# Block products that close with token block 0 first, gate rows turned by TensorE, identity products in waits, and time steps with 32 standing columns

## The chip, the core and the metric

The kernel runs as one program on one core of a Trainium2 chip. The metric is device time in microseconds (us), the median of three runs. A core has TensorE (PE: products into the eight banks of PSUM, and transposes), VectorE (DVE), ScalarE (ACT: functions, with tables that are loaded when the function changes), GpSimd (POOL) and SyncE (SP), which here issues nearly all weight transfers. The engines run on their own and wait for one another through semaphores; each engine takes its instructions in the order of the program.

## What is computed

Two layers over 256 tokens of width 1024, all in float32. Every sub-layer is an RMSNorm, a shift and scale from the conditioning vector c (adaLN), the sub-layer itself, a second RMSNorm, a gate from c, and a residual addition.

```python
# layer 0: pooling mixer and S5 state space, then a dense SwiGLU
# layer 1: Mamba-2 SSD mixer, then a top-2-of-8 expert SwiGLU
def _modulate(x, g, shift, scale):
    return _rmsnorm(x, g) * (1.0 + scale) + shift
def _swiglu(h, w_gate, w_up, w_down):
    return (jax.nn.silu(h @ w_gate) * (h @ w_up)) @ w_down
...
def _mamba2_mixer(h, w_in, conv_w, conv_b, dt_bias, a_log, d_skip, norm_g, w_out):
    proj = h @ w_in                                   # z, xbc, dt_raw
    xbc = jax.nn.silu(causal_depthwise_conv(xbc) + conv_b)
    dt = jax.nn.softplus(dt_raw + dt_bias)            # the time steps, 32 heads
    a = -jnp.exp(a_log)
    y = _ssd_scan(xs, dt, a, bm, cm) + d_skip[:, None] * xs
    y = _rmsnorm(y * jax.nn.silu(z), norm_g)
    return y @ w_out
# after every sub-layer: x = x + gate * _rmsnorm(y, norm_g)
```

## The kernel before

**Stages.** In this order the program runs: adaLN rows and the S5 mixer (up to about 170 us of the profile), the dense SwiGLU with its down projection (170 to 400), the input projection and convolution of the SSD mixer (410 to 535), its scan (535 to 622), its output projection (625 to 675), the router (678 to 700), and eight experts one after the other (701 to 1537). Nothing schedules the work: the order on each engine is the order in which the code of its block is written, and all waits are written out.

**Block products.** The two projections back to width 1024 (`group_products`, n = 2 for the dense SwiGLU and n = 3 for the SSD mixer) are split 2 x 2, over token blocks of 128 and over halves of 512 columns, and done with seven products instead of eight from sums of the operands. Each product has a bank of PSUM. In the last group the products end in the order `CLOSING`, and VectorE puts the four parts of the result together as they end (`residual_of_sums`, `add_part`). Parts 0 and 1 are the halves of token block 0, parts 2 and 3 those of block 1. As soon as a part is whole, ScalarE squares and sums it (`sum_squares`), in the order `OUT_ORDER`, and VectorE multiplies it with the gate row (`scale_part`). The two sums of a block are added (`sum_squared`), ScalarE takes the root, and VectorE finishes the block (`finish`: reciprocal, then x = x + part x reciprocal). In the old order both blocks are whole only near the end: `finish(0)` stands behind the sums of block 1.

**What follows a closing.** For n = 2, TensorE does the product of adaLN row 22 (`ada_mm`), ScalarE copies it (`ada`, behind `sum_squares` in its order), TensorE turns it into columns (`ada_turn`) and does row 23; then it transposes the normalised x (`turn_x`) and starts the input projection of the SSD mixer, 32 blocks of 128 columns (`xbc`, n = 0 to 31). For n = 3, it transposes block 0 of x, does the thin products of the router's bias (`rw`, 8 columns), then two identity products, transposes block 1, and goes on with the router. An identity product (`stay_warm`) writes a result that nobody reads.

**Gate rows.** The gate of a sub-layer is made as columns, `gg[128, 8]` (`gate_cols`), and is needed as a row over all partitions. ScalarE's queue stores it to memory with 8 numbers of a partition side by side (`save_gate`), and a second transfer spreads it over the partitions (`spread_gate`). The row therefore lies in an order in which VectorE reads every eighth number.

**Time steps.** After block n = 0 of `xbc`, TensorE multiplies the 256 tokens with the 32 columns `dtw`: for each of two token blocks eight products, the tokens standing and 32 columns moving. VectorE and ScalarE make dt and dt x a from them ahead of the first convolution. TensorE needs the result behind block n = 4, and block n needs the convolution of block n - 4, since the blocks go through four banks.

**Weights.** SyncE loads weights into a ring of seven slots, and the experts' weights in pieces of 1 MB into 21 places, each when TensorE has freed it (`tile_used`) or, for the first, when the stage that used the place is over (`x_ready`, `sq_done`).

## Time and profile before

| | us |
|---|---|
| median of three runs (lowest, highest) | 1552.44 (1551.18, 1552.77) |
| the profiled execution, its own time | 1553.03 |
| its span | 1551.2 |
| TensorE busy | 1490.8 (96%) |
| VectorE, ScalarE, GpSimd busy | 484.8, 214.5, 82.9 |
| share of TensorE in the chain that ended last | 88% |
| expert products, lines 2086 and 2125, share of that chain | 29% and 15% |
| mean memory traffic | 317 GB/s |

The busy time of an engine counts its instructions from start to end; products overlap in TensorE, so that a busy TensorE may still run slowly. PEclk is the granted clock as a share of 2.4 GHz: 0.50 is 1.2 GHz. A wait costs time only where nothing else keeps the end waiting, so each place has to be read for itself. Some records of products are missing from the trace, so counts are sometimes a little low.

### The profile page before, as it was taken

The page shows a single profiled execution, that of the slowest core. Times are in us where ns is not written, and L with a number is a line of the kernel's source. Part 1 is how long each engine was busy: PE and PEld are TensorE (multiplying, and loading weights), DVE is VectorE, ACT ScalarE, POOL GpSimd, SP SyncE. Part 2 cuts the span into 40 slices and gives each one's busy share as a digit, 9 for nine tenths or more (in the row PEclk, how much of TensorE's full clock was granted, in tenths as well). Part 3 has the DMA queues.
Part 4 walks back from the last instruction along what each step waited for, and adds up shares of the span by engine and source line. Part 5 has one row for each costly group of instructions (what it writes and reads, how often), then busy time and mean ns, then how long its engine had stood idle before and what let it go on. Part 6 is the DMA issues. An engine that isn't in the chain of part 4 may idle for free.

```text
span 1551.2 us, 23446 instructions
## 1 busy us (share of the span) xinstructions
PE 1490.8 (96%) x10011; PEld 855.9 (55%) x10012; DVE 484.8 (31%) x996; ACT 214.5 (14%) x414; POOL 82.9 (5%) x105
## 2 busy tenths in 40 slices
PE   7999999999999999989998799999999999999997
PEld 6645788864688765463433333443456734567533
DVE  6792444446555556662020110010110010200202
ACT  3332200000321154220000000000000010000001
POOL 5260000000000022000000000000000000000000
PEclk9999999999999999989999999999999999999999
DMA  9678668784345425758999999989999999999995
GB/s 336 234 271 291 223 253 305 256 308 167 109 180 215 169 69 212 283 217 330 408 412 407 410 412 409 404 282 409 409 411 407 408 413 408 410 410 404 411 398 206
DMA packets 160939, 491.41 MB, mean 317 GB/s; under 512 B 16368, under 2 KB 19376, under 8 KB 148528
## 3 DMA queue, kind: packets, MB, share of 16 engines
q1 hardware_dynamic: 153024, 482.52, 80.5%
q10 hardware_dynamic: 7792, 7.14, 1.5%
q8 instruction: 90, 1.47, 0.4%
q14 instruction: 33, 0.27, 0.0%
HBM read 488.54 MB, written 1.09 MB: 316 GB/s over the span
## 4 chain that ended last, share of the span: by engine, by line
PE 88%; DMA 4%; DVE 4%; issue 2%; SPq 1%; ACT 0%; POOL 0%; DVEq 0%
PE bank L2086 29%; PE bank L1578 23%; PE bank L2125 15%; PE bank L1825 7%; PE bank L1930 4%; DMA arena<-in_moe_w_down 2%; PE bank L2049 2%; PE bank L2078 2%; DMA ring<-in_mix_w_in 1%; PE bank L2106 1%; PE bank L1945 1%; PE bank L1592 1%; PE bank L1603 1%; DMA ring<-in_ada_w 1%; SPq L488 1%
## 5 line engine op out<-in xcount | busy, mean ns | idle before, releaser
L2086 PE MATMUL bank<-ring,arena 128*32 128x256 f32 (+2 forms) x3336 | 391.2, 449 | 14.6 <-issue 11.3
L2086 PEld LDWEIGHTS bank<-ring,arena 128*32 128x32 f32 (+1 forms) x3336 | 169.1, 122 | 219.3 <-issue 159.9
L1578 PE MATMUL bank<-arena,ring 128*128 128x256 f32 x1264 | 283.3, 383 | 2.5 <-PE bank L1578 1.5
L1578 PEld LDWEIGHTS bank<-arena,ring 128*128 128x128 f32 x1264 | 239.2, 192 | 36.8 <-issue 3.4
L1503 DVE TENSOR_TENSOR arena<-arena,bank 128x512 f32<-128x512 f32 (+2 forms) x42 | 24.3, 597 | 559.9 <-PE bank L2086 511.0
L2125 PE MATMUL bank<-arena 128*32 128x256 f32 (+1 forms) x1368 | 161.2, 458 | 2.2 <-DMA arena<-in_moe_w_down 2.2
L2125 PEld LDWEIGHTS bank<-arena 128*32 128x32 f32 (+1 forms) x1368 | 63.3, 120 | 91.4 <-issue 68.8
L940 ACT ACTIVATE arena<-bank 128x512 f32<-128x512 f32 (+2 forms) x42 | 21.0, 525 | 614.5 <-PE bank L2106 521.4
L2125 PE MATMUL bank<-ring,arena 128*32 128x256 f32 (+1 forms) x760 | 90.7, 458 | 2.2 <-DMA ring<-in_moe_w_down 2.2
L2086 PE MATMUL bank<-arena 128*32 128x256 f32 (+1 forms) x760 | 91.9, 458 | 0.0
L1825 PE MATMUL bank<-arena 128*128 128x512 f32 x152 | 67.2, 592 | 0.0
L2086 PEld LDWEIGHTS bank<-arena 128*32 128x32 f32 (+1 forms) x760 | 35.4, 120 | 52.0 <-issue 41.7
L2125 PEld LDWEIGHTS bank<-ring,arena 128*32 128x32 f32 (+1 forms) x760 | 35.2, 120 | 50.9 <-issue 35.8
L1930 PE MATMUL bank<-ring,arena 128*128 128x512 f32 x128 | 57.7, 593 | 0.4 <-PE bank L1578 0.4
L996 DVE SCALAR_TENSOR_TENSOR arena<-ring,cT,arena 128x512 f32<-128x512 f32 x70 | 52.6, 751 | 2.1
L1825 PE MATMUL bank<-ring,arena 128*128 128x512 f32 x114 | 51.5, 594 | 1.0 <-DVE arena L1037 0.7
L1825 PEld LDWEIGHTS bank<-arena 128*128 128x128 f32 x152 | 28.9, 190 | 36.4 <-issue 36.4
L1488 DVE TENSOR_SCALAR arena<-bank,gs,mod 128x128 f32<-128x128 f32 x64 | 21.9, 406 | 81.4 <-PE bank L1578 81.4
L1517 DVE TENSOR_TENSOR arena<-arena,bank 128x512 f32<-128x512 f32 x32 | 21.9, 688 | 78.3 <-PE bank L2049 77.6
L1578 PE MATMUL bank<-ring,arena 128*128 128x512 f32 x96 | 42.2, 595 | 2.3 <-ACT arena L775 1.1
L609 POOL TENSOR_TENSOR arena<-arena,ring 128x512 f32<-128x512 f32 x31 | 39.4, 1293 | 53.3 <-DVE arena L1226 37.8
L1825 PEld LDWEIGHTS bank<-ring,arena 128*128 128x128 f32 x114 | 21.4, 190 | 28.0 <-issue 26.5
(322 smaller groups left out, 1206.4 us busy)
## 6 DMA issues: line engine op xcount, KB each, us to landing
ring<-in_moe_w_gate SPq DMA_DIRECT2D x96, 1024.0 KB, 19.7
ring<-in_moe_w_up SPq DMA_DIRECT2D x88, 1024.0 KB, 18.5
arena<-in_moe_w_down SPq DMA_DIRECT2D x72, 1024.0 KB, 18.3
ring<-in_ada_w SPq DMA_DIRECT2D x24, 2048.0 KB, 9.6
ring<-in_moe_w_down SPq DMA_DIRECT2D x40, 1024.0 KB, 14.8
ring<-in_m_w_in SPq DMA_DIRECT2D x12, 2048.0 KB, 7.9
arena<-in_moe_w_up SPq DMA_DIRECT2D x24, 1024.0 KB, 18.4
arena<-in_moe_w_gate SPq DMA_DIRECT2D x16, 1024.0 KB, 19.1
```

The costliest lines, as they stand in the source:

```text
L609: c.inc(g.tensor_tensor(qq[q % 4][:, k], zz[q % 2][:, k:k + 2], tables[:, 1 - k, q:q + 1, :].broadcast_to([P, 2, TOK]), ALU.mult), "q_ready")
L996: c.then(stt(o, w[:, kc], cT[:, kc, 0:1], o, ALU.mult, ALU.add), "ada_summed" if kc == KC - 1 else step)
L1488: ins = ts(hcur3[:, kc], bank(kc // 4, 4, P)[:, kc % 4], gs[:, kc:kc + 1], mod[:, 1, 3, kc:kc + 1], ALU.mult, ALU.add)
L1503: ins = tt(sg[:, b, 0:w], sg[:, b, 0:w], ps[2 + b][:, 0:w], ALU.mult)
L1517: tt(o, o, ps[banks[i]][:, :], ALU.add).then_inc(s["acc_done"], 1)
L1578: ins = mm(out_, l, r, start=i == 0, stop=i == len(pairs) - 1, **kw)
L1825: ins = mm(ps[M_BANKS[n][m - 1]][:, :], l, r, start=g == 0 and p == 0, stop=g == GROUPS[n] - 1 and p == k_ // 2 - 1)
L1930: ins = mm(ps[6 + zi % 2][:, :], hT[:, kc, P * b:P * b + P], w[:, kc], start=kc == 0, stop=kc == KC - 1)
L2049: mm(ps[banks[i]][:, :], gates[:, P * (i // 2):P * (i // 2) + P], y_sb[:, HALF * (i % 2):HALF * (i % 2) + HALF], start=True, stop=True).th ...
L2078: ins = mm(ps[base][:, nb * m * i:nb * m * (i + 1)], sl[:, kc - half * rows, P * i:P * i + P], hcur3[:, kc, 0:nb * m], start=kc == 0 and i ...
L2086: ins = mm(ps[base + b // per][m * h:m * h + m, w * (b % per):w * (b % per) + w], hcur3[:, kc, m * b:m * b + m], sl[:, kc - half * rows, w ...
L2125: ins = mm(ps[4 + b // per][m * h:m * h + m, w * (b % per):w * (b % per) + w], sg[:, 0, nb * m * q + m * b:nb * m * q + m * (b + 1)] if up ...
```

## The change

- In the last group of both block products, product 4 now comes before product 2, the parts are squared in the order 1, 0, 2, 3, and block 0 is finished (root, reciprocal, residual) ahead of the addition of product 3.
- A gate is turned on TensorE (`turn_gate`: 8 columns into 8 rows of 128), copied by ScalarE and stored as rows, so that the spread row lies in the order of the columns of x. VectorE's multiplies read it straight.
- Identity products are added: 2 ahead of `turn_x(3)`, 4 ahead of the transposes of block 0 in the router, and 8 instead of 2 between its two blocks.
- The time-step product has the 32 columns of `dtw` standing and 256 tokens moving, in four column groups that run side by side; VectorE copies the four partial results to `s5_tmp`, and two products with `pick` add them, behind block n = 1. `time_steps` and ScalarE's part of it stand behind the first convolution. `pick` is 32 wide instead of 8 and is made earlier.
- Two semaphores of the constants become one.

```diff
+WARM_SUMS, WARM_BLOCK = 4, 8
-USUAL, CLOSING = (1, 2, 3, 5, 6, 7, 4), (1, 6, 7, 5, 2, 4, 3)
+USUAL, CLOSING = (1, 2, 3, 5, 6, 7, 4), (1, 6, 7, 5, 4, 2, 3)
-        OUT_ORDER = ((0, 2, 1, 3), (1, 2, 0, 3), (1, 2, 0, 3))
+        OUT_ORDER = ((0, 2, 1, 3), (1, 0, 2, 3), (1, 0, 2, 3))
+        gate_rows = area(19328, P)[0:KC]
...
-                    if k >= 2:
-                        b = k - 2
+                    if k % 2:
+                        b = i // 2
...
             def save_gate(n):
 
-                act.wait_ge(s["gg_ready"], n)
-                act.dma_start(gate_rows_out[n - 1].rearrange("(p k) -> p k", p=P), gg[:, n % 2]).then_inc(s["c_in_gate_saved"], 16)
+                act.wait_ge(s["gate_turned"], n)
+                act.wait_ge(s["c_in_gate_saved"], 64 + 16 * (n - 1))
+                c.then(f(gate_rows, ps[7][0:KC, TOK:TOK + P], ACT.Copy), "act_step")
+                act.dma_start(gate_rows_out[n - 1].rearrange("(k p) -> k p", p=P), gate_rows).then_inc(s["c_in_gate_saved"], 16)
...
-            act.wait_ge(s["l1_in"], 96)
-            c.inc(f(hd[:, TMP1, 0], bro[:, HEADS:2 * HEADS], ACT.Exp), "a_exp")
-            act.wait_ge(s["dt_pre"], 1)
-            c.then(f(hd[:, TMP0], hd[:, TMP0], ACT.Exp), "act_step")
-            c.inc(f(hd[:, TMP0], hd[:, TMP0], ACT.Ln, bias=1.0), "dt_ln")
...
                 c.inc(f(dst, conv[:, n % 2], ACT.Silu), "silu_done")
+                if n == 0:
...
-                    o = part[i].rearrange("q (k p) -> q k p", k=4)
-                    c.inc(tt(o, o, rows_.rearrange("q (p k) -> q k p", k=KC)[:, 4 * (i % 2):4 * (i % 2) + 4], ALU.mult), step)
+                    c.inc(tt(part[i], part[i], rows_[:, HALF * (i % 2):HALF * (i % 2) + HALF], ALU.mult), step)
...
-                add_part(2, 2, 2)
                 dve.wait_ge(s["small_gate_in"], 160 + 16 * n)
                 scale_part(0)
                 add_part(0, 0, 4, ALU.subtract)
+                add_part(2, 2, 2)
+                sum_squared(0)
                 scale_part(1)
-                sum_squared(0)
+                finish(0)
                 add_part(3, 3, 3)
                 scale_part(2)
                 sum_squared(1)
-                finish(0)
                 scale_part(3)
                 finish(1)
...
+            c.inc(v.tensor_reduce(pick[:, :], ident.rearrange("p (j r) -> p r j", j=4), AX.X, ALU.add), "dt_taken")
             dve.wait_ge(s["dt_mm"], 1)
+            c.inc(v.tensor_copy(s5_tmp[:, :], ps[3][:, 0:TOK]), "dt_taken")
+
+            def time_steps():
+
+                dve.wait_ge(s["l1_in"], 96)
+                dve.wait_ge(s["dt_mm"], 2)
...
+            def turn_gate(n):
+
+                pe.wait_ge(s["gg_ready"], n)
+                pe.wait_ge(s["c_in_gate_saved"], 64 + 16 * (n - 1))
+                turn(ps[7][0:KC, TOK:TOK + P], gg[:, n % 2], ident[:, :]).then_inc(s["gate_turned"], 1)
...
             ada_mm(2 * NADA - 1)
+            stay_warm(WARM_ROUTE, 5)
...
                 if n == 0:
                     pe.wait_ge(s["l1_in"], 96)
+                    for kc in range(KC):
+                        j = kc % 4
+                        ins = mm(ps[3][32 * j:32 * j + 32, 0:TOK], dtw[:, kc, :], hT[:, kc], start=kc < 4, stop=kc >= 4)
+                    ins.then_inc(s["dt_mm"], 1)
+                if n == 1:
                     pe.wait_ge(s["ada_copied"], NADA + 2)
+                    pe.wait_ge(s["dt_taken"], 2)
                     for b in range(NB):
-                        ins = chain(ps[6][:, HEADS * b:HEADS * b + HEADS],
-                                    [(hT[:, kc, P * b:P * b + P], dtw[:, kc, :]) for kc in range(KC)])
+                        ins = mm(ps[6][:, HEADS * b:HEADS * b + HEADS], s5_tmp[:, P * b:P * b + P], pick[:, :],
+                                 start=True, stop=True)
                     ins.then_inc(s["dt_mm"], 1)
+                if n == 2:
+                    turn_gate(3)
...
-            pe.wait_ge(s["rwg_ready"], 2)
+            pe.wait_ge(s["rwg_ready"], 1)
+            stay_warm(WARM_SUMS, 3)
...
-                    stay_warm(WARM_ROUTE, 4)
+                    stay_warm(WARM_BLOCK, 4)
```

**VectorE at the closing of the dense SwiGLU.** A row with a bank is an `add_part`; a row from arena alone is a `scale_part`; stat is the sum of two squares, rst the reciprocal, x the finished block. Before, from product 2 on:

```order
L1068 TENSOR_TENSOR arena<-arena,bank1 128x512
L1075 TENSOR_TENSOR arena<-arena 128x512
L1068 TENSOR_TENSOR arena<-arena,bank5 128x512
L1075 TENSOR_TENSOR arena<-arena 128x512
L1080 TENSOR_TENSOR stat<-stat 128x1
L1068 TENSOR_TENSOR arena<-arena,bank2 128x512
L1075 TENSOR_TENSOR arena<-arena 128x512
L1080 TENSOR_TENSOR stat<-stat 128x1
L1086 RECIPROCAL rst<-stat 128x1
L1090 SCALAR_TENSOR_TENSOR x<-arena,rst,x 128x1024
L1075 TENSOR_TENSOR arena<-arena 128x512
```

And now, from the first multiply on:

```order
L1079 TENSOR_TENSOR arena<-arena 128x512
L1073 TENSOR_TENSOR arena<-arena,bank5 128x512
L1073 TENSOR_TENSOR arena<-arena,bank1 128x512
L1084 TENSOR_TENSOR stat<-stat 128x1
L1079 TENSOR_TENSOR arena<-arena 128x512
L1090 RECIPROCAL rst<-stat 128x1
L1094 SCALAR_TENSOR_TENSOR x<-arena,rst,x 128x1024
L1073 TENSOR_TENSOR arena<-arena,bank2 128x512
L1079 TENSOR_TENSOR arena<-arena 128x512
L1084 TENSOR_TENSOR stat<-stat 128x1
L1079 TENSOR_TENSOR arena<-arena 128x512
```

The finishing of block 0 has moved from behind the second sum to ahead of the addition of product 3 (bank2).

**TensorE from adaLN row 22 to block n = 3 of the SSD input projection.** L1603 and L1613 are the adaLN products, dtw and pick the time steps. Before:

```order
L1603 MATMUL bank<-ring,cT 32x512 x8
L1612 MATMUL bank<-ones,arena 128x1 x4
L1603 MATMUL bank<-ring,cT 32x512 x8
L1620 MATMUL bank<-ident,arena 128x128 x16
L1612 MATMUL bank<-ones,arena 128x1 x4
L1592 MATMUL bank<-arena,ring 128x256 x8
L1578 MATMUL bank<-dtw,arena 128x32 x16
L1578 MATMUL bank<-arena,ring 128x256 x16
L1874 MATMUL bank<-ident,arena 128x128 x2
L1578 MATMUL bank<-arena,ring 128x256 x8
```

And now:

```order
L1613 MATMUL bank<-ring,cT 32x512 x8
L1595 MATMUL bank<-ident 128x128 x2
L1630 MATMUL bank<-ident,arena 128x128 x16
L1622 MATMUL bank<-ones,arena 128x1 x4
L1602 MATMUL bank<-arena,ring 128x256 x8
L1917 MATMUL bank<-arena,dtw 32x256 x8
L1588 MATMUL bank<-arena,ring 128x256 x8
L1923 MATMUL bank<-pick,s_tmp 128x32 x2
L1588 MATMUL bank<-arena,ring 128x256 x8
L1638 MATMUL bank<-ident,gg 8x128
L1894 MATMUL bank<-ident,arena 128x128 x2
L1588 MATMUL bank<-arena,ring 128x256 x8
```

Two identity products stand ahead of the transposes, eight products of 32 x 256 in place of sixteen of 128 x 32, the two adding products behind block n = 1, and the gate's transpose behind n = 2.

**TensorE at the closing of the SSD mixer**, from the last products to the router. Before:

```order
L1825 MATMUL bank<-ring,arena 128x512 x2
L1999 MATMUL bank<-ident,x 128x128 x8
L1578 MATMUL bank<-rw,mod 128x8 x8
L1585 MATMUL bank<-ident 128x128 x2
L1999 MATMUL bank<-ident,x 128x128 x8
L1585 MATMUL bank<-ident 128x128 x2
L2011 MATMUL bank<-arena,cT 32x256 x8
```

And now:

```order
L1842 MATMUL bank<-ring,arena 128x512 x4
L1595 MATMUL bank<-ident 128x128 x4
L2028 MATMUL bank<-ident,x 128x128 x8
L1588 MATMUL bank<-rw,mod 128x8 x8
L1595 MATMUL bank<-ident 128x128 x8
L2028 MATMUL bank<-ident,x 128x128 x8
L1595 MATMUL bank<-ident 128x128 x2
L2040 MATMUL bank<-arena,cT 32x256 x8
```

Four identity products stand ahead of the transposes of block 0, and eight instead of two between the blocks.

## Rows read from the trace of the kernel before

**Rows 1.** The page's busy times: us (share of the span) xinstructions.

```profile
PE 1490.8 (96%) x10011; PEld 855.9 (55%) x10012; DVE 484.8 (31%) x996; ACT 214.5 (14%) x414; POOL 82.9 (5%) x105
```

**Rows 2.** Stretches: length, busy us (instructions) of the engines, PEclk, DMA share, GB/s.

```profile
402.30:404.05 1.75, 0.96 (x8) 0.96 (x8) 1.71 (x2) 1.12 (x3) 0.00 (x0) 1.00 1.03 376
406.00:411.00 5.00, 2.97 (x25) 2.71 (x25) 3.15 (x9) 3.13 (x7) 0.00 (x0) 1.00 0.25 93
414.50:417.40 2.90, 2.90 (x28) 2.90 (x26) 0.00 (x0) 0.00 (x0) 0.00 (x0) 1.00 0.00 0
417.50:424.30 6.80, 6.80 (x20) 5.63 (x20) 3.00 (x9) 3.50 (x5) 0.00 (x0) 0.50 0.00 0
676.90:687.10 10.20, 8.71 (x42) 8.52 (x42) 4.86 (x10) 3.73 (x10) 1.14 (x2) 0.50 0.96 366
1246.90:1250.30 3.40, 3.40 (x10) 1.21 (x8) 0.00 (x0) 0.00 (x0) 0.00 (x0) 0.50 1.01 412
```

**Rows 3.** The same view ahead of the first expert and in the expert stage.

```profile
694.00:703.00 9.00, 7.06 (x54) 5.72 (x54) 6.48 (x33) 0.00 (x0) 0.00 (x0) 1.00 0.02 5
720.00:1000.00 280.00, 267.08 (x1330) 102.09 (x1327) 23.12 (x49) 13.86 (x27) 0.00 (x0) 1.00 1.02 409
```

**Rows 4.** Timeline of TensorE, 404 to 428 us: start, us, instruction, idle before it.

```profile
404.07 1.92 PE L1603 MATMUL bank<-ring,cT 128*32 128x512 f32 x16
...
408.67 1.09 PE L1620 MATMUL bank<-ident,arena 128*128 128x128 f32 x8 [0.36 <-DVE arena L1004]
...
410.97 3.69 PE L1592 MATMUL bank<-arena,ring 128*128 128x256 f32 x16 [0.42 <-DVE arena L1016]
414.50 4.15 PE L1578 MATMUL bank<-dtw,arena 128*128 128x32 f32 x32
418.46 10.04 PE L1578 MATMUL bank<-arena,ring 128*128 128x256 f32 x32
```

**Rows 5.** Timeline of VectorE at the closing of the dense SwiGLU.

```profile
398.47 0.68 DVE L1068 TENSOR_TENSOR arena<-arena,bank 128x512 f32<-128x512 f32 x1
...
400.26 0.68 DVE L1068 TENSOR_TENSOR arena<-arena,bank 128x512 f32<-128x512 f32 x1
...
402.34 1.28 DVE L1090 SCALAR_TENSOR_TENSOR x<-arena,rst,x 128x1024 f32<-128x1024 f32 x1
...
404.84 1.28 DVE L1090 SCALAR_TENSOR_TENSOR x<-arena,rst,x 128x1024 f32<-128x1024 f32 x1
```

**Rows 6.** Timeline of ScalarE there: the copy of adaLN row 22.

```profile
402.46 0.58 ACT L663 ACTIVATE arena<-bank 128x512 f32<-128x512 f32 x1
```

**Rows 7.** Timeline of TensorE at the closing of the SSD mixer and in the router.

```profile
678.39 1.94 PE L1999 MATMUL bank<-ident,x 128*128 128x128 f32 x8 [3.87 <-DVE x L1090]
680.12 3.42 PE L1578 MATMUL bank<-rw,mod 128*128 128x8 f32 x16
...
684.39 1.92 PE L1999 MATMUL bank<-ident,x 128*128 128x128 f32 x8
...
687.09 1.35 PE L2011 MATMUL bank<-arena,cT 128*32 128x256 f32 x16
...
689.04 0.61 PE L2016 MATMUL bank<-pick,s_tmp 128*128 128x8 f32 x4 [0.18 <-DVE s_tmp L1394]
689.51 2.03 PE L1585 MATMUL bank<-ident 128*128 128x128 f32 x16
```

**Rows 8.** Timeline of TensorE in a three-block expert: dense products of 128x32 by 256.

```profile
1141.01 5.36 PE L2086 MATMUL bank<-arena 128*32 128x256 f32 x96
```

**Rows 9.** Groups by line and shape: count, busy us, mean ns, idle before.

```profile
L1317 DVE TENSOR_TENSOR arena<-arena 128x512 f32<-128x512 f32 x16 | 11.0, 688 | 0.0
...
L1075 DVE TENSOR_TENSOR arena<-arena 128x512 f32<-128x512 f32 x8 | 8.8, 1098 | 0.2
```

**Rows 10.** Timeline of VectorE: the second multiply with the first gate row.

```profile
147.34 1.08 DVE L1131 TENSOR_TENSOR arena<-bank,arena 128x512 f32<-128x512 f32 x1 [3.03 <-ACT arena L679]
```

**Rows 11.** Timeline of VectorE: the finishing of block 0 at the SSD closing.

```profile
676.96 1.28 DVE L1090 SCALAR_TENSOR_TENSOR x<-arena,rst,x 128x1024 f32<-128x1024 f32 x1
```

More of the change, by code:

```diff
@@ L167, in hybrid_trunk @@
         rwg = cT[:, :, 0:NE]
-        pick = sb("pick", [P, NE])
+        pick = sb("pick", [P, HEADS])
         bro = sb("bro", [P, 3 * HEADS + NE])
@@ L871, in _ @@
                 c.inc(f(dst, conv[:, n % 2], ACT.Silu), "silu_done")
+                if n == 0:
+                    act.wait_ge(s["l1_in"], 96)
+                    c.inc(f(hd[:, TMP1, 0], bro[:, HEADS:2 * HEADS], ACT.Exp), "a_exp")
+                    act.wait_ge(s["dt_pre"], 1)
+                    c.then(f(hd[:, TMP0], hd[:, TMP0], ACT.Exp), "act_step")
+                    c.inc(f(hd[:, TMP0], hd[:, TMP0], ACT.Ln, bias=1.0), "dt_ln")
                 if n == 4:
@@ L1129, in residual @@
                     at = slice(HALF * (i % 2), HALF * (i % 2) + HALF)
-                    row = rows_.rearrange("q (p k) -> q k p", k=KC)[:, 4 * (i % 2):4 * (i % 2) + 4]
-                    c.inc(tt(tmp[:, i // 2, at].rearrange("q (k p) -> q k p", k=4), bank(base + i, 4, P), row, ALU.mult), step)
+                    c.inc(tt(tmp[:, i // 2, at], ps[base + i][:, :], rows_[:, at], ALU.mult), step)
                     if k == 2:
@@ L1273, in _ @@
             mods(2 * NADA - 2, 2 * NADA)
-            dve.wait_ge(s["l1_in"], 96)
+            dve.wait_ge(s["consts"], 2)
+            c.inc(v.tensor_reduce(pick[:, :], ident.rearrange("p (j r) -> p r j", j=4), AX.X, ALU.add), "dt_taken")
             dve.wait_ge(s["dt_mm"], 1)
-            dt_bias = bro[:, 0:HEADS].unsqueeze(1).broadcast_to([P, NB, HEADS])
-            c.then(tt(hd[:, DA], bank(6, NB, HEADS), dt_bias, ALU.add), step)
-            c.inc(stt(hd[:, TMP0], hd[:, DA], -1.0, hd[:, DA], ALU.mult, ALU.min), "dt_pre")
-            c.inc(ts(hd[:, DT], hd[:, DA], 0.0, None, ALU.max), step)
-            dve.wait_ge(s[step], c.n[step])
-            dve.wait_ge(s["dt_ln"], 1)
-            dve.wait_ge(s["a_exp"], 1)
-            c.then(tt(hd[:, DT], hd[:, DT], hd[:, TMP0], ALU.add), step)
-            c.then(stt(hd[:, DA], hd[:, DT], -1.0, hd[:, TMP1, 0:1].broadcast_to([P, NB, HEADS]), ALU.mult, ALU.mult),
-                   "da_ready")
+            c.inc(v.tensor_copy(s5_tmp[:, :], ps[3][:, 0:TOK]), "dt_taken")
+            def time_steps():
+                dve.wait_ge(s["l1_in"], 96)
+                dve.wait_ge(s["dt_mm"], 2)
+                dt_bias = bro[:, 0:HEADS].unsqueeze(1).broadcast_to([P, NB, HEADS])
+                c.then(tt(hd[:, DA], bank(6, NB, HEADS), dt_bias, ALU.add), step)
+                c.inc(stt(hd[:, TMP0], hd[:, DA], -1.0, hd[:, DA], ALU.mult, ALU.min), "dt_pre")
+                c.inc(ts(hd[:, DT], hd[:, DA], 0.0, None, ALU.max), step)
+                dve.wait_ge(s[step], c.n[step])
+                dve.wait_ge(s["dt_ln"], 1)
+                dve.wait_ge(s["a_exp"], 1)
+                c.then(tt(hd[:, DT], hd[:, DT], hd[:, TMP0], ALU.add), step)
+                c.then(stt(hd[:, DA], hd[:, DT], -1.0, hd[:, TMP1, 0:1].broadcast_to([P, NB, HEADS]), ALU.mult, ALU.mult),
+                       "da_ready")
             for n in range(32):
@@ L1299, in _ @@
                 c.inc(stt(y[:, 3:TOK], p[:, 0:TOK - 3], tap(0), y[:, 3:TOK], ALU.mult, ALU.add), "conv_done")
+                if n == 0:
+                    time_steps()
                 if n == 10:
@@ L1305, in _ @@
             scale_cols(4, MODS1, mod[:, 1, 4], norm_col(1, 2))
-            dve.wait_ge(s["consts"], 2)
-            c.inc(v.tensor_reduce(pick[:, :], ident.rearrange("p (j r) -> p r j", j=4)[:, 0:NE, :], AX.X, ALU.add), "rwg_ready")
             c.inc(tt(rwg, rw[:, :, :], gs[:, :].unsqueeze(2).broadcast_to([P, KC, NE]), ALU.mult), "rwg_ready")
@@ L1854, in _ @@
                 group_products(2, g, act_f[:, 4 * t:4 * t + k_], AT["down", t], k_)
+                if g == 1:
+                    turn_gate(2)
             pe.wait_ge(s["part_summed"], 1)
@@ L2015, in _ @@
             for b in range(NB):
-                ins = mm(ps[5][:, NE * b:NE * b + NE], s5_tmp[:, P * b:P * b + P], pick[:, :], start=True, stop=True)
+                ins = mm(ps[5][:, NE * b:NE * b + NE], s5_tmp[:, P * b:P * b + P], pick[:, 0:NE], start=True, stop=True)
             ins.then_inc(s["route_mm"], 1)
```

17 lines of the change are left out of this document (9 added, 8 removed).

## The prediction, made before the changed kernel was run

> **What bounds the kernel now.** I read the page's busy times first, then the granted clock and the weight traffic stretch by stretch, then the timelines of TensorE, VectorE and ScalarE around the places of the change. TensorE is busy for 1490.8 of 1551.2 us [rows 1], so the time is TensorE's work, its few waits, and the stretches in which it runs slowly. Three stretches at half clock (1.2 instead of 2.4 GHz) stand in [rows 2]: 6.8 us from 417.5, 10.2 us from 676.9, 3.4 us from 1246.9. The change works around the first two. What stood ahead of the first was no idleness but 2.9 us of thin products (28 instructions with 32 moving columns, clock still 1.00). Ahead of the second TensorE had stood still for 3.87 us [rows 7]. The reader should also see that 402.3 to 404.05 (TensorE busy 0.96 of 1.75 us) and 406 to 411 (transposes and one-column products, busy 2.97 of 5.00 us) kept 1.00.
>
> From 720 to 1000 us the weights of the experts run at 409 GB/s with a DMA share of 1.02, so the expert stage leans on them. But from 694 to 703 us they move at 5 GB/s [rows 3]: the prefetch is full, and the stream restarts when TensorE frees its first tiles. What is won ahead of 703 us should therefore reach the end.
>
> **The change part by part.** The sum is made against the profiled execution, 1553.03 us (span 1551.2, and 1.8 around it); the median of the runs shown, 1552.44, is 0.6 lower, and I take that off at the end.
>
> **1. Closing of the feed-forward block.** VectorE's additions at 398.47 and 400.26 start as the sixth and the last product end [rows 5]; the products are 1.7 us apart, so the fifth ends near 396.7. Product 4 is now the fifth, product 2 the sixth, product 3 the last as before. The gate rows now lie in a row in memory, so their multiply should take what a plain 128x512 one takes, 0.69 instead of 1.10 us [rows 9]. Walked through with these durations, VectorE subtracts product 4 at 397.1, ScalarE's square of that part is done at 398.6, the root of block 0 at 399.7, and block 0's x at 401.4 instead of 402.34 + 1.28 = 403.6 [rows 5]. But this finishing step now stands ahead of the addition of product 3, which starts at 401.3 instead of 400.26. Square, sum and root of block 1 follow, the root of block 1 at 403.1 instead of about 402.3. VectorE still finishes block 1 at 405.1 instead of 406.1, since it has two slow multiplies and one finishing step less behind the root.
>
> What is late next is TensorE. Behind the root of block 1 on ScalarE is queued the copy of an adaLN row (402.46 [rows 6]), and TensorE's column turn and next adaLN product (404.07 [rows 4]) wait for that copy. It moves to about 403.3, the adaLN product to 404.9 to 406.8, two identity products follow (0.5), then the 16 transposes (2.1, as now): end at 409.45 against 408.67 + 1.09 = 409.76 [rows 4]. I take a gain of **0.3 us**; with the identity products hidden it would be 0.8, and if the copy is 0.6 later than I reckon it is a loss of 0.3. The wait of TensorE between the two adaLN products grows from 1.8 to 2.6 us.
>
> **2. Time steps.** The 32 instructions of the old form hold TensorE from 414.50 to 418.46 [rows 4], 3.96 us. The new form has 8 products, 16 instructions of 128x32 by 256 columns, four side by side. Dense rows of this shape take 5.36 us for 96, or 0.056 each, so 0.9 us [rows 8]; the same 16 instructions with waits between them in the router take 1.35 [rows 7]. I take 0.9, since nothing is waited for between them. VectorE's copy of the result lies beside the next block of products. The two products that add the four parts cost about 0.5 (0.61 with its end [rows 7]). Gain 3.96 - 0.9 - 0.5 = **2.6 us**, bounds 2.1 (both dearer prices) and 3.0 (the adding products as thin as 0.1).
>
> The thin products were what stood ahead of the fall of the clock. From 418.46 on TensorE took 10.04 us for two blocks; at full clock one takes 3.69 with its end and 3.53 from its start to what follows, two 7.2 [rows 4]. With dense products in place of thin ones I expect no fall there: 10.0 - 7.2 = **2.8 us**; if the clock falls all the same, nothing.
>
> VectorE and ScalarE do the time steps behind the first convolution now; queued behind VectorE's wait for the two adding products is the second convolution, and behind ScalarE's steps its second SiLU, with a table load more. I reckon them done at about 423, while TensorE asks for them after its fifth block near 430, and for the second convolution only before its sixth. The cover is some 7 us, so this costs nothing; past that each us is one us.
>
> **3. Gate rows.** Three transposes of 8 columns on TensorE: eight full ones take 1.09 us [rows 4], so 0.14 each. The first lies in the wait for the gated linear unit; the other two stand in dense work and cost **0.3 us**. The store now waits for the transpose and a ScalarE copy. For gate 1 that is at most 1 us, and VectorE, after its first multiply with that row, waits 3.03 us for ScalarE again [rows 10], so it is hidden; the other two are stored long ahead of their use. The moved constants (iota, pick) lie in idle time of VectorE.
>
> **4. Closing of the SSD block.** In the old order block 0's x is ready at 676.96 + 1.28 = 678.24 [rows 11], and TensorE then runs at half clock: transposes, the thin router-bias products, two identity products and the second transposes, from 678.39 to 684.39 + 1.92 = 686.31 [rows 7]. By the walk of part 1, here with ScalarE's slower square and one VectorE step more, block 0 is ready at 676.05 and block 1 at 680.05. TensorE fills 1.0 us of the wait with four identity products. At full clock it then needs 1.06 for eight transposes, 2.0 for the bias products (half of 3.42 would be 1.7; the thin rows of part 2 give 16 x 3.96 / 32), 2.0 for eight identity products (2.03 [rows 7]) and 1.06: 676.2 + 6.1 = 682.3. Gain **4.0 us**. With the clock falling at the start of this stretch it is 1.94 + 3.42 + 2 x 2.0 + 1.92 = 11.3, to 687.5: a loss of 1.2, since eight identity products are dearer than two.
>
> **Sum:** 0.3 + 2.6 + 2.8 - 0.3 + 4.0 = 9.4 us, if the clock holds everywhere. I doubt that it holds at both closings. The wait of 2.6 us in part 1 lies between 1.75 us, which kept the clock, and 3.87, which lost it; in part 4 some 0.6 us of waiting and 2.0 us of thin products stand together. The shortest stretch at half clock, 3.4 us [rows 2], costs up to 1.7 us. My forecast keeps one of them: 9.4 - 1.7 = 7.7, so 1553.03 - 7.7 - 0.6 = **1544.7 us**.
>
> A rule of the Trainium skill speaks against part 4. First the row: from 406 to 411 us TensorE did nothing but transposes and one-column products, and the granted clock stayed 1.00 [rows 2]. The page "TensorE: Matmul & The Clock Gate" (Part 4: PE-mode transpose) says that transposes are not counted as activity that lifts the clock. By that rule the transposes of block 0 would be no help and the clock would fall again there, which is the third case below; the row speaks against it, though the dense work on either side of it lies near.
>
> **The rivals.** The clock holds throughout: 9.4 us, **1543.0**. For it: dense work or identity products now stand in every gap; against it: the two gaps just named.
>
> The clock falls at the start of the SSD closing again, and eight identity products are paid at half clock: part 4 is -1.2 instead of 4.0, so 9.4 - 5.2 = 4.2 us, **1548.2**.
>
> The change doesn't reach the end, because the expert stage is paced by its weights: with the stream no earlier, TensorE waits it out, and the time is **1552**. For it: share 1.02; against it: the 9 us at 5 GB/s ahead of the first expert, of which the stream is not the cause.
>
> Slower: the clock falls in the longer wait between the adaLN products and does not come back until after the time steps. Each us at half clock there costs half a us. Against the kernel before, with the loss of 1.2 at the SSD closing, the change is then -0.3 - 2.6 + 0.3 - 2.8 + 1.2 + L/2 for a stretch of L us. It decides for slower by 3.1 us from L = 15 on, half again the longest stretch seen (10.2); at L = 20 it gives **1558**.
>
> **How the numbers follow.** One stretch left, 0.40; none, 0.27; the SSD closing lost, 0.18; paced by weights, 0.10; slower, 0.05. The range takes in the first three with the bounds of parts 1 and 2 and an expert stage that differs by about 1 us from run to run: 1541.5 to 1549.5. A measurement of this kernel can tell about 0.2%, 3.1 us, from no change. Faster by more than that are the first three but for the upper end of the third: 0.83; within it 0.12; slower 0.05.
>
> **What would show it.** In the profile of the changed kernel: a granted clock of 1.00 from 414 to 430 us and blocks of 3.5 us there; about 1.4 us for the two forms of time-step products; multiplies with the gate rows at 0.69; block 0's x about 2.2 us ahead of now in both closings; the adaLN copy on ScalarE about 0.8 us later; from 676 to 687 at most one stretch at 0.50; the first expert about 8 us earlier, with the same distances from there on. I am wrong if the clock falls in the longer wait for more than one short stretch, if rows in a row multiply no faster, or if TensorE waits for weights in the first expert.

## The result and the profile after

The changed kernel takes 1538.53 us (median of three runs, 1538.11 to 1541.96) against 1552.44: a ratio of 0.9921 with an interval of 0.99 to 0.9942. The forecast was 1544.7 with a range of 1541.5 to 1549.5. The direction is right, the size is not: nearly 14 us came where 7.7 were forecast, and the time lies below the range. The profiled execution is the fastest of the three, 1538.11 us with a span of 1536.4; it stands against 1553.03 and 1551.2 before, so 14.8 us of span have to be found.

The page's busy times of the changed kernel, as in [rows 1]:

```profile
PE 1482.9 (97%) x10026; PEld 848.1 (55%) x10027; DVE 480.8 (31%) x997; ACT 215.6 (14%) x418; POOL 83.0 (5%) x105
```

TensorE at the closing of the dense SwiGLU and in the time steps, the timeline that answers to [rows 4]:

```profile
400.17 1.92 PE L1613 MATMUL bank<-ring,cT 128*32 128x512 f32 x16 [0.30 <-PE bank L1842]
403.74 1.05 PE L1622 MATMUL bank<-ones,arena 128*128 128x1 f32 x8 [1.65 <-ACT arena L665]
404.72 1.93 PE L1613 MATMUL bank<-ring,cT 128*32 128x512 f32 x16
406.57 0.71 PE L1595 MATMUL bank<-ident 128*128 128x128 f32 x4
407.12 1.91 PE L1630 MATMUL bank<-ident,arena 128*128 128x128 f32 x16
408.87 0.95 PE L1622 MATMUL bank<-ones,arena 128*128 128x1 f32 x8
410.24 3.69 PE L1602 MATMUL bank<-arena,ring 128*128 128x256 f32 x16 [0.42 <-DVE arena L1021]
413.86 1.07 PE L1917 MATMUL bank<-arena,dtw 128*32 128x256 f32 x16
414.86 3.72 PE L1588 MATMUL bank<-arena,ring 128*128 128x256 f32 x16
418.42 0.53 PE L1923 MATMUL bank<-pick,s_tmp 128*128 128x32 f32 x4
418.78 3.70 PE L1588 MATMUL bank<-arena,ring 128*128 128x256 f32 x16
422.32 0.27 PE L1638 MATMUL bank<-ident,gg 128*8 128x128 f32 x1
```

The input projection starts at 410.24 instead of 410.97, and the time steps take 1.00 + 0.36 us from start to start, in place of 3.96. VectorE at the same closing, which answers to [rows 5] (finishing of block 0, addition of product 3, finishing of block 1):

```profile
399.92 1.28 DVE L1094 SCALAR_TENSOR_TENSOR x<-arena,rst,x 128x1024 f32<-128x1024 f32 x1
401.12 0.68 DVE L1073 TENSOR_TENSOR arena<-arena,bank 128x512 f32<-128x512 f32 x1
...
403.59 1.28 DVE L1094 SCALAR_TENSOR_TENSOR x<-arena,rst,x 128x1024 f32<-128x1024 f32 x1
```

And TensorE from the closing of the SSD mixer to the router, as in [rows 7]:

```profile
669.01 1.13 PE L1595 MATMUL bank<-ident 128*128 128x128 f32 x8 [0.30 <-PE bank L1842]
670.29 1.09 PE L2028 MATMUL bank<-ident,x 128*128 128x128 f32 x8 [0.15 <-DVE x L1094]
671.22 1.85 PE L1588 MATMUL bank<-rw,mod 128*128 128x8 f32 x16
672.93 2.03 PE L1595 MATMUL bank<-ident 128*128 128x128 f32 x16
674.80 1.04 PE L2028 MATMUL bank<-ident,x 128*128 128x128 f32 x8
```

The stretches, as in [rows 2] and [rows 3] (length, busy us of PE, PEld, DVE, ACT and POOL, granted clock, DMA share, GB/s): the time steps, the SSD closing, and the stretch ahead of the first expert.

```profile
413.80:424.30 10.50, 10.50 (x64) 8.75 (x64) 5.52 (x15) 5.18 (x8) 0.00 (x0) 1.00 0.00 0
668.70:679.20 10.50, 9.70 (x84) 8.30 (x84) 7.12 (x17) 6.76 (x16) 2.29 (x3) 1.00 0.84 319
683.50:692.50 9.00, 7.09 (x54) 5.74 (x54) 6.47 (x33) 0.00 (x0) 0.00 (x0) 1.00 0.37 147
```

Both places that stood at 0.50 are now at 1.00. The transposes of block 1 end at 675.84 instead of 686.31, and the first expert starts at 690.87 instead of 701.37: 10.50 us are won by then, near the 9.4 of the clean sum. The 147 GB/s ahead of the first expert, where [rows 3] has 5, is the end of the prefetch, which now runs until 687 us; from there the weights stand still until some 3 us behind the start of the first expert, as before.

The 10.50 us are one pair of profiles. The start of the router's gather (the products that collect the first expert's tokens), 695.67 before and 685.19 now, was 691.14 and 693.27 in two more profiles of the old code ahead of it (b_pad32 and b_near02 below), and 683.80 to 688.61 in eight with the whole change: 7.5 us between the means.

The other 4.3 us come from behind it, where the change edits nothing. From the gather ahead of the third expert to the next gather the kernel before takes 159.16 us, the changed one 156.07. The timeline of TensorE where the third expert is entered, before:

```profile
870.21 3.65 PE L2125 MATMUL bank<-arena 128*64 128x512 f32 x16
876.53 3.19 PE L2086 MATMUL bank<-ring,arena 128*64 128x512 f32 x13 [2.67 <-issue]
882.29 11.38 PE L2086 MATMUL bank<-ring,arena 128*64 128x512 f32 x51 [2.57 <-issue]
```

And in the changed kernel:

```profile
859.55 3.65 PE L2154 MATMUL bank<-arena 128*64 128x512 f32 x16
865.98 13.95 PE L2115 MATMUL bank<-ring,arena 128*64 128x512 f32 x64 [2.77 <-issue]
```

The view of waits has their sum from the router to the end (us, times, longest), before and after:

```profile
PE bank L2086 <- issue: 11.3, 5, 3.2
```

```profile
PE bank L2115 <- issue: 7.7, 4, 2.8
```

An "issue" wait is one for which these views name no releaser. TensorE branches here to the code for the number of token blocks of the next expert. Before, it waits, runs 13 products and waits again; in the changed kernel the second wait is missing. The wait on entering the sixth expert went from 3.18 to 2.42 us, that on the eighth from 1.34 to 1.00, and the stretch at 0.50 behind the former [rows 2] is gone.

### The profile page after: what moved, and what is told of

Its sections match the earlier page's. It is cut to its first block, busy times and chain, and to the rows that moved or that the text cites. A ratio compares the mean times of both kernels' runs of the same rounds, so it can differ in the third digit from the quotient of the medians.

```text
span 1536.4 us, 23485 instructions
## 1 busy us (share of the span) xinstructions
PE 1482.9 (97%) x10026; PEld 848.1 (55%) x10027; DVE 480.8 (31%) x997; ACT 215.6 (14%) x418; POOL 83.0 (5%) x105
## 4 chain that ended last, share of the span: by engine, by line
PE 89%; DMA 4%; DVE 3%; issue 2%; SPq 1%; ACT 1%; POOL 0%; DVEq 0%; ACTq 0%
PE bank L2115 29%; PE bank L1588 23%; PE bank L2154 14%; PE bank L1842 7%; PE bank L1958 4%; DMA arena<-in_moe_w_down 3%; PE bank L2078 2%; PE bank L2107 2%; PE bank L2135 1%; PE bank L1613 1%; DMA ring<-in_ada_w 1%; PE bank L1973 1%; SPq L490 1%; PE bank L1602 1%; PE bank L1622 1%
```

## The experiments

Two theories were set against each other. **P, the place:** the change makes TensorE's program 32 instructions longer ahead of the experts, so their code lies elsewhere in the instruction stream, and the waits behind the branches are waits for code that depend on that. **W, the time:** the experts meet the weight stream at another moment. The names of the runs begin with a for variants of the changed kernel and b for variants of the kernel before. All ratios are taken against the kernel before, run beside them (medians 1550.4 to 1551.5 us).

| run | median us (runs) | ratio to before | interval |
|---|---|---|---|
| b_pad32 | 1547.63 (10) | 0.9977 | 0.9961 to 0.9994 |
| a_pad224 | 1544.53 (10) | 0.9953 | 0.9935 to 0.9971 |
| a_again | 1541.12 (4) | 0.9925 | 0.9896 to 0.9954 |
| a_pad64 | 1540.00 (4) | 0.9925 | 0.9898 to 0.9952 |
| a_pad112 | 1542.21 (4) | 0.9939 | 0.9916 to 0.9963 |
| a_noid | 1537.81 (5) | 0.9915 | 0.9888 to 0.9941 |
| a_olddt | 1543.69 (5) | 0.9946 | 0.9923 to 0.9969 |
| a_oldclose | 1543.97 (5) | 0.9951 | 0.9931 to 0.9972 |
| a_near2 | 1534.82 (4) | 0.9896 | 0.987 to 0.9923 |
| a_near02 | 1533.97 (6) | 0.9883 | 0.9863 to 0.9904 |
| a_near_all | 1532.53 (5) | 0.9886 | 0.9869 to 0.9904 |
| b_near02 | 1542.62 (8) | 0.9942 | 0.9926 to 0.9958 |

**The place alone, and the change without it.** A block that no branch of this input reaches is put ahead of the experts' code (with 7 products in b_pad32, 55 in a_pad224):

```diff
+                with nc.body("not_reached", valid_engines=(mybir.EngineType.PE,)):
+                    stay_warm(7, 3)
+                    pe.sem_inc(s["e_turned"], 1)
+                    pe.sem_inc(s["gT_mm"], 1)
+                    pe.br("expert0_form3")
```

> The kernel before, with 32 instructions that are never executed put ahead of the experts' code in TensorE's program, so that each expert's code lies at the place that it has in the changed kernel. Nothing else changes. Theory P (place): the waits on entering the experts (before: 1.54, 2.67 and 2.57, 3.18, 1.34 us; changed: 1.50, 2.77 and none, 2.42, 1.00) come from where the code lies in the instruction stream. Then the second wait on entering the third expert is gone (2.6 us), the next two are about 2.4 and 1.0, and the time is 1549 to 1550, or 1547 to 1548 if the half-clock stretch behind the fourth wait goes as well (1.7). Theory W (when): they come from when the stage meets the weight stream; then the waits are as in the kernel before and the time is 1552.4.

> The changed kernel with 224 instructions that are never executed ahead of the experts' code. The instruction queue moves 88 packets of 1.44 MB, 16.4 KB each, or 256 instructions of 64 bytes; 224 more bring the experts to the same place within such a piece as in the kernel before (32 + 224 = 256). Theory P: the second wait on entering the third expert comes back with about 2.6 us, the later ones with 3.2 and 1.3, and the time is 1541 to 1544. Theory W: waits as in the changed kernel, 1538.5.

The entries of the third and the sixth expert in b_pad32, then in a_pad224:

```profile
872.80 13.95 PE L2086 MATMUL bank<-ring,arena 128*64 128x512 f32 x64 [2.69 <-issue]
...
1238.53 8.79 PE L2086 MATMUL bank<-ring,arena 128*64 128x512 f32 x32 [2.42 <-issue]
```

```profile
869.62 4.89 PE L2115 MATMUL bank<-ring,arena 128*64 128x512 f32 x13 [2.79 <-issue]
875.12 11.38 PE L2115 MATMUL bank<-ring,arena 128*64 128x512 f32 x51 [0.61 <-issue]
...
1239.05 8.71 PE L2115 MATMUL bank<-ring,arena 128*64 128x512 f32 x32 [3.22 <-issue]
```

The second wait goes from the one kernel and comes back in the other, behind the same 13 products; the sixth expert's wait is 2.42 in b_pad32 and 3.22 in a_pad224, as P has it. W is out: each run differs from its kernel by instructions that are not executed, and the moment does not decide. The gather ahead of the third expert starts at 859.28 in a_pad224, between 858.91 in a_oldclose and 859.97 in a_olddt (both below), which have no second wait. The second wait of a_pad224 is short because these 13 products ran at half clock: 2.79 + 4.89 + 0.61 = 8.29 us from the branch to the second batch, before 2.67 + 3.19 + 2.57 = 8.43. So the second batch came equally late after the branch, whether its forerunners ran fast or slowly.

The trace also holds the times of the packets of the instruction queue (q8 on the page: 90 before, 88 in the changed kernel, of 16 KB each). In all profiles together 47 "issue" waits of this kind stand where TensorE enters an expert, and each ends 1.45 to 1.73 us after such a packet has landed. In the kernel before, packets land at 874.84 and 880.69 and TensorE starts at 876.53 and 882.29. In b_pad32 they land at 871.28, ahead of the start at 872.80, and at 877.05, while the 64 products run. The waits are waits for code.

The two ratios split the result. The place alone is worth 0.23% (3.6 us, interval 0.9 to 6.1), and the change without the move of code 0.47%: 1552.44 x 0.9953 = 1545.1 us, 1542.3 to 1547.9. The profiles agree: from the router's gather to the end it takes 855.5 and 855.8 us at the old place (the kernel before and a_pad224), and 851.2 to 853.7, mean 852.7, in six profiles at the new one (the changed kernel, a_again, b_pad32, a_noid, a_olddt, a_oldclose).

**The same kernel again.**

> The changed kernel once more, on the chip of its variants, for how much one kernel's granted clock differs from run to run. Theory P: whatever the clock does, the waits on entering the experts are those of its first profile, 2.8 us and no second wait, 2.4, 1.0. If the half-clock stretches come by chance at the gaps that are left, this profile shows some where the first showed none between 44 and 1529 us; if they are set by the code, it shows none. Time 1538 to 1540.

The waits on entering the experts were 2.67, 2.52 and 0.98. Between 44 and 1529 us one stretch was not at 1.00 (863.6 to 870.4, mean 0.75), at the wait on entering the third expert. The profile of the result had none. The four runs went from 1536.5 to 1542.26; the median of all seven runs of this kernel is 1540.2.

**Further along the stream.** The same block with 15 and with 27 products:

> The changed kernel with 64 instructions that are never executed ahead of the experts' code. 32 instructions moved the wait on entering the sixth expert from 3.2 to 2.4 us and that on entering the eighth from 1.34 to 1.0, and took the second wait on entering the third away. If these waits go on falling with the place in the piece at that rate, 64 more give 0.9 and 0.35 and the time is 2.0 to 2.3 us less, 1536 to 1536.5. If the waits have a floor (the fetch of the first piece, 2.7 us, on entering the third expert, did not move with 32), they stay at 2.4 and 1.0 or less by parts, 1537.5 to 1538.5. Theory W: nothing changes.

> The same with 112 instructions. The code of the third expert then begins 115 of 256 instructions into a piece if 32 brought it to its start, with 141 left, 15 us at 0.107 us each, more than the 5.6 us between the first and the second piece (8.3 less 2.7): no second wait. The sixth expert's code begins 198 in, 58 left, 6.2 us: hardly a second wait there. By the fall with the place the waits on entering the sixth and the eighth expert are gone, 1535; by the floor they are 2.4 and 1.0, 1538.5; if the sixth now runs out of its first piece, a second wait of up to 1 us stands there, 1539.

With 64 instructions the sixth expert waits 1.14 us and the eighth not at all, as the fall with the place had it. With 112 the sixth doesn't wait, but the eighth does, for 4.28 us: that was not foreseen. There the packet begins 1.6 us after TensorE's last product, while for the waits of 1.0 us it had begun 1.7 us ahead of it; what decides that moment stays open. Neither run is clearly faster than the changed kernel: with 1540.00 and 1542.21 us both lie above the times expected from shorter waits (1536 to 1536.5, and 1535). In a_pad64 TensorE waits five times some 0.5 us for the weights of the eighth expert, where the profile of the result has two such waits.

**Parts undone.** First the identity products (`WARM_SUMS, WARM_BLOCK = 0, 2`), then the time steps, then the order:

```diff
-USUAL, CLOSING = (1, 2, 3, 5, 6, 7, 4), (1, 6, 7, 5, 4, 2, 3)
+USUAL, CLOSING = (1, 2, 3, 5, 6, 7, 4), (1, 6, 7, 5, 2, 4, 3)
...
-                sum_squared(0)
                 scale_part(1)
-                finish(0)
+                sum_squared(0)
                 add_part(3, 3, 3)
                 scale_part(2)
                 sum_squared(1)
+                finish(0)
```

> The changed kernel without the 4 identity products ahead of block 0's transposes at the SSD closing and with 2 in place of 8 between the blocks; instructions that are never executed keep the experts' code where it is. Theory C (the identity products hold the clock): TensorE stands still some 1.5 us ahead of block 0 and again ahead of block 1, the granted clock falls there for 6.8 to 10 us, and the time is 1541 to 1544. Theory O (the order of closing is enough, the gaps being shorter than the 3.87 us of the kernel before): the clock holds, the products lie in waits anyway, and the time is 1538 to 1539.

> The changed kernel with the time-step product as it was before: 16 products with 32 moving columns behind block 0, VectorE's and ScalarE's steps ahead of the first convolution. The experts' code keeps its place within a piece of 256 instructions. By my prediction's part 2 the first expert starts 5.1 to 5.4 us later than in the changed kernel (690.87): 3.96 - 1.4 for the products and 2.8 for a stretch of 6.8 us at half clock, time 1543 to 1544. If the thin products did not lower the clock by themselves (the rival: the fall in the kernel before came from the gaps ahead of them), 2.4 us and 1541.

> The changed kernel with the closing order of the kernel before in both block products (product 2 ahead of 4, block 0 finished behind the sums of block 1); gate rows, identity products and time steps as changed. By the walk of my prediction block 0 is then ready 2.2 us later in each closing, and TensorE waits some 2 us longer ahead of the SSD closing's first transposes; with the identity products in the wait and the clock held the router starts 1.5 to 2.2 us later than in the changed kernel, and the feed-forward closing costs 0 to 0.5: 1540 to 1541. If the clock falls in the longer wait, 2 to 4 us more: 1542 to 1545. Rival: what was gained at the SSD closing is due to the identity products alone, then 1538.5.

The SSD closing in a_noid (timeline of TensorE, then the stretch):

```profile
668.97 1.06 PE L2028 MATMUL bank<-ident,x 128*128 128x128 f32 x8 [1.68 <-DVE x L1094]
669.87 1.95 PE L1588 MATMUL bank<-rw,mod 128*128 128x8 f32 x16
671.68 1.20 PE L1595 MATMUL bank<-ident 128*128 128x128 f32 x4
672.84 1.97 PE L2028 MATMUL bank<-ident,x 128*128 128x128 f32 x8
```

```profile
669.00:675.80 6.80, 6.74 (x46) 6.23 (x48) 4.55 (x12) 4.85 (x13) 1.14 (x2) 0.75 0.98 378
```

And in a_oldclose:

```profile
670.08 1.09 PE L2028 MATMUL bank<-ident,x 128*128 128x128 f32 x8 [2.05 <-DVE x L1094]
671.01 3.31 PE L1588 MATMUL bank<-rw,mod 128*128 128x8 f32 x16
674.17 3.76 PE L1595 MATMUL bank<-ident 128*128 128x128 f32 x16
677.72 1.15 PE L2028 MATMUL bank<-ident,x 128*128 128x128 f32 x8
```

The order is what counts. Without the identity products the wait for block 0 is 1.68 us (3.87 before), the clock does fall, and yet the time is no longer: from the cumulative-sum products of the SSD mixer to the router's gather it is 255.15 us against 254.76. So in this one profile theory C is right on the clock and theory O on the time; that fewer products stand between the blocks would account for it. With the products but in the old order the wait is longer, the clock falls, and the eight products are paid at half clock: 259.98 us, more than the 259.34 of the kernel before. Its median is 3.8 us above the 1540.2.

With the old time steps the projection up to its cumulative-sum products takes 23.79 us (one stretch, 416.4 to 423.2 at 0.75), with the new ones 20.19. The median is 3.5 us above the 1540.2, and the first expert starts 3.85 us later (694.72), between the 5.1 to 5.4 of my prediction's part 2 and the 2.4 of the rival: the clock fell, but for 3.4 us and not for 6.8.

**Code where the branch goes.** The form of an expert that this input enters is placed right behind the code from which it is entered:

```diff
-                for nb, m in FORMS:
+                for nb, m in sorted(FORMS, key=lambda f: f[0] != {0: 1, 2: 2}.get(e, 3)):
```

> The changed kernel with the code of the third expert's form for two token blocks put right behind the code of the second expert, from which this input enters it; the forms of the other experts stay where they are. Theory P: a branch to code that lies next needs no fetch (entering the fifth and the seventh expert, whose code lies next, shows no wait), so the wait of 2.7 to 2.9 us on entering the third expert goes, and with it the half-clock stretch behind it that most profiles show (1.7): from the second expert's last gather to the next, 153.3 us in place of 156.1 to 157.9, time 1536 to 1537.5 against 1540.2 (median of the seven runs of the changed kernel so far). Rival: the weight stream sets the pace of this stretch as well; then TensorE waits for weights instead and the time is 1539 to 1541.

> The same, and the first expert's form for one block put right behind the router's code, from which it is entered. Theory P: the wait of 1.5 to 2.0 us on entering the first expert goes too. If the weight stream restarts that much earlier the end comes earlier by as much: 1534 to 1536. Rival: the wait ahead of the first expert is not a fetch but the reading of the count that the branch needs; it stays, and the time is that of the run before.

> Both moves of code on the kernel before. Theory P: 1.5, 2.67 and 2.57 us of waits go, 6.8 us, time 1543.5 to 1545 against 1550.4 to 1551.1; the waits on entering the sixth and the eighth expert stay at 3.2 and 1.3. Rival: the weight stream takes back a part, 1546 to 1548.

TensorE's timeline in a_near02, entering the first and the third expert:

```profile
690.34 0.38 PE L2070 MATMUL bank<-ident,s_tmp 128*128 128x128 f32 x2
690.65 7.09 PE L2115 MATMUL bank<-ring,arena 128*64 128x512 f32 x32
...
859.37 3.65 PE L2154 MATMUL bank<-arena 128*64 128x512 f32 x16
862.85 13.90 PE L2115 MATMUL bank<-ring,arena 128*64 128x512 f32 x64
```

Both waits are gone, and no packet of the queue q8 lands between 860.11 and 884.97 us, so the third expert's code was at hand. The count that the branch reads was not the cause of the first wait. From the gather ahead of the third expert to the next it takes 153.08 us. On the kernel before the same line is worth 0.58% (9.0 us, interval 6.5 to 11.5), in line with the 6.8 us of its waits and 1.0 us more by which its later waits are shorter (2.66 and 0.90, though that code lies where it did). The medians of a_near2 and a_near02, 1534.82 and 1533.97, lie below all seven runs of the changed kernel (1536.5 to 1542.3); a_near2 is 1.2 us better than the best that was expected, and the two are not told apart.

**What is left.**

> As the version with the first and the third expert's code moved, and the code of the fourth to eighth expert's forms that this input takes also placed one behind the other, so that the sixth and the eighth expert are entered without a fetch. Theory P: the waits of 2.2 and 1.1 us there go. Theory F (from 1030 us on the weights run at 409 GB/s without a break, and their last pieces set the end): TensorE waits for weights instead, above all in the eighth expert; from the fourth expert's gather to the gate rows it takes 504 us as in all profiles with few waits (504.4 and 504.5 in the two before), and the time stays 1533 to 1535. If the compute sets this stretch, 501 to 502 us and 1531.

TensorE in the eighth expert of a_near_all, and the stretch from 1030 us on there:

```profile
1503.21 1.95 PE L2115 MATMUL bank<-ring,arena 128*64 128x256 f32 x16 [0.74 <-DMA ring<-in_moe_w_up]
1505.70 1.94 PE L2154 MATMUL bank<-ring,arena 128*64 128x512 f32 x8 [0.54 <-DMA ring<-in_moe_w_down]
1508.09 1.94 PE L2154 MATMUL bank<-ring,arena 128*64 128x512 f32 x8 [0.45 <-DMA ring<-in_moe_w_down]
1511.79 1.94 PE L2154 MATMUL bank<-arena 128*64 128x512 f32 x8 [1.77 <-DMA arena<-in_moe_w_down]
1514.25 1.94 PE L2154 MATMUL bank<-arena 128*64 128x512 f32 x8 [0.52 <-DMA arena<-in_moe_w_down]
```

```profile
1030.00:1500.00 470.00, 470.00 (x5145) 247.65 (x5144) 50.82 (x111) 27.28 (x61) 0.00 (x0) 1.00 1.02 409
```

No wait for code is left there, and 4.0 us of waits for weights stand in the eighth expert instead. From the fourth expert's gather to the gate rows it takes 504.70 us, where a_near2 and a_near02 with 3.0 and 3.3 us of code waits took 504.45 and 504.48. So far theory F holds: what the code waits gave up, the weights of the eighth expert took. Its median, 1532.53, lies between the 1531 of the rival and the 1533 to 1535 of F and is not told apart from a_near02; the profiled execution, at 1537.99, is one of its two slowest.

## Why the prediction was wrong, step by step

**The step that failed** is the expert stage, put into the sum as unchanged: "the first expert about 8 us earlier, with the same distances from there on". ("What is won ahead of 703 us should therefore reach the end" held: the 10.50 us came through.) The stage holds branches, and the change moves the code behind them by 32 instructions; that term stands nowhere in the sum. It measured 3.6 us by b_pad32, and 1544.7 less 3.6 is 1541.1. In the profile of the result the distances shrank by 4.3 us. The row with the waits was there to be read before, 11.3 us at four entries, and I read it as part of the stage. The other 2.6 us, from 1541.1 to 1538.5, are within what this kernel's runs differ by (1536.5 to 1542.3): the median of all seven, 1540.2, is 0.9 below the 1541.1.

The Trainium skill, "Runtime: NRT & Kernel Launch", section "Instruction fetch mechanics", says that code is fetched in blocks of 256 instructions and that a taken branch to a block not at hand waits for a fetch. The trace agrees: with 32 and 224 instructions, 256 together, the second wait at the third expert is back and the sixth expert waits 3.22 us (3.18 with none), and in a_near02 code that lies next is entered without a wait.

**The deduction of 1.7 us** for one short stretch at half clock was not paid in the profiled run, where every slice from 44 to 1529 us shows 1.00. Nine profiles have both changed closings with their identity products (one of them, a_olddt, with the old time steps). Three show a stretch of 3.4 us between 404 and 410 us, just behind the longer wait between the adaLN products that I named: the second adaLN product takes 3.2 to 3.6 us there instead of 1.92. None shows one at the SSD closing. So the place was right, and over the nine the stretch costs some 0.5 us on average and not 1.7. That a_pad224, which has the change at the old place of the code, gives 1545.1 by its ratio, beside the forecast of 1544.7, is in part luck: the profile on which the sum was built has longer half-clock stretches at the time steps and at the SSD closing than the others of the old code (parts 2 and 4), and the deduction that was too large makes up for it.

**1. Closing of the feed-forward block.** The walk was right: block 0's x at 401.20 (forecast 401.4), block 1's at 404.87 (405.1), the wait between the adaLN products 2.63 us (2.6), gain 0.5 us without the 0.2 that came from ahead (0.3). The multiplies with the gate rows take 0.69 us, as reckoned.

**2. Time steps.** 1.36 us where 1.4 were reckoned, and 5.2 us won up to the cumulative sums where 2.6 + 2.8 were. The split was off: at full clock the thin products take 3.49 us (b_pad32), so the form gives 2.1, my lower bound; part of the 3.96 [rows 4] was already half clock. And thin products do not always lower the clock: in b_pad32 the whole stretch from 414.3 to 424.8 stands at 1.00. Over four profiles with the old form the stretch from the first block to the cumulative sums takes 25.36, 22.00, 23.79 and 23.77 us, against 20.18 to 20.20 with the new one: 3.5 us on average and not 5.4, since a stretch of 6.8 us was the longest of the four (0, 3.4 and 3.4 in the others). VectorE was done with the time steps at 422.0 (423 reckoned), TensorE asked at 430.4: hidden.

**3. Gate rows.** A transpose costs TensorE 0.11 us (422.32 to 422.43; 0.14 reckoned). VectorE's wait behind its first multiply with the first row grew from 3.03 [rows 10] to 3.55 us, mostly the 0.4 that the multiply no longer takes: the store is hidden.

**4. Closing of the SSD block.** Block 0's x at 670.24, which is 676.05 on the clock of the kernel before (the last product ends 5.81 us earlier), and 676.05 was reckoned. The gain was 4.7 us (4.0 forecast; 10.47 at the end of the second transposes, less 5.81), since the thin bias products took 1.71 and not 2.0 and the eight products 1.87. The cause was told half right: the order is worth nearly all of it, the identity products 0.4 us (a_noid). In b_pad32 and b_near02, where the old closing had 6.8 and not 10.2 us at half clock, it takes 258.27 and 258.72 us instead of 259.34, so that the gain is 3.5 and 4.0 us against these.

**The rivals.** The SSD closing did not fall. "Paced by weights", 0.10, failed on its condition, "with the stream no earlier". TensorE does wait for weights in the second expert, 14 times and 7.7 us before, 13 times and 7.4 us in the changed kernel, but the stream restarts with the first expert's start, at 704 us before and 693.5 now, and so the 10.5 us arrived in full. Only what is won behind the restart meets the weights again, in the eighth expert (a_near_all). The slower case did not appear: the stretch in three of nine profiles is 3.4 us long, and the case needed 15. The Trainium skill's rule of "TensorE: Matmul & The Clock Gate" (Part 4: PE-mode transpose), weighed ahead, is not decided: with dense identity products around the transposes the clock held, and in a_noid, where it fell, TensorE had also stood still for 1.68 us.

## What to carry to other kernels

Where a program branches, every instruction added ahead of the branch moves the code behind it; count the "issue" waits behind the branches before summing, and give them a term with both signs. Then put the likeliest target right behind the branch: one line of code order was worth some 6 us on the changed kernel and 9.0 on the kernel before, where all the edits without the move of code were worth 7.3 (0.47%). And ask of every gain which pace it meets next: what was won ahead of the first expert moved the weight stream with it and reached the end, what was won at the last entries the weights of the eighth expert took back. And a sum built on one profile takes over that profile's chance stretches: read a second one.

## What was not expected of the hardware

Each wait for code ended 1.45 to 1.73 us after a 16 KB packet of instructions had landed. The first wait on entering the third expert was 2.67 to 2.91 us in the ten profiles in which its code does not lie right behind the branch, and where a second batch waited, it came 8.3 to 8.4 us after the branch. The waits on entering the sixth and the eighth expert moved with the place, 3.2, 2.4, 1.1 and 0 us, and 1.3, 1.0, 0 and 4.3 us, for 0, 32, 96 and 144 instructions; they follow the moment at which the packet begins, and what sets that moment is not explained. And the granted clock fell at different gaps in different executions of the same code, so that one profile does not tell whether a gap costs.
